# Dilated attention: the projections read h's tokens class by class as the moving operand, instead of their writers sorting them

### What does this kernel compute?

```python
DILATED_GROUPS = ((128, 1), (512, 4), (2048, 16))

h = rmsnorm_2(x, norm1_g[l])
proj = h @ w_in[l]
qkv = proj[..., :QKV_COLS].reshape(B, S, 3, N_DIL, ATTN_HEADS_PER_GROUP, HEAD_DIM)
for g, (window, dilation) in enumerate(DILATED_GROUPS):
    q = partial_rope(qkv[:, :, 0, g], positions)
    k = partial_rope(qkv[:, :, 1, g], positions)
    o, lse = dilated_attention(q, k, qkv[:, :, 2, g], window, dilation)

def dilated_attention(q, k, v, window, dilation):
    # the tokens are split into `dilation` residue classes; in each class a band
    # of span window//dilation, on blocks of 128 queries that see their own and the previous block
    def strided(t):
        t = jnp.pad(t, pad).reshape(B, L_pad, dilation, H, Dh).transpose(0, 2, 1, 3, 4)
        return t.reshape(B, dilation, nb, BLK, H, Dh)
    qs = strided(q * (Dh ** -0.5))
    kb = with_prev(strided(k))
    vb = with_prev(strided(v))
    s = jnp.einsum('brnqhd,brnkhd->brnhqk', qs, kb)
    s = jnp.where(mask, s, -jnp.inf)
    m = jnp.max(s, axis=-1, keepdims=True)
    p = jnp.exp(s - m)
    den = jnp.sum(p, axis=-1)
    lse = m[..., 0] + jnp.log(den)
    o = jnp.einsum('brnhqk,brnkhd->brnqhd', p, vb) / den
```

### What does the change do?

`feature_tiles` gets the dilation. Where it is over 1, the moving operand is a view of `h` that takes the tokens of one class after another: with `dil` 4 every 4th element (16 bytes apart), 256 of each of two classes; with `dil` 8 every 8th (32 bytes apart), 128 of each of four. A tile's half is now half of the classes instead of half of the tokens. The number and size of the matmuls is the same. The bank then holds the tokens in sorted order: the additions on VectorE and the copies on ScalarE read and write contiguously, and the two multiplications on VectorE read their tables (`COSR`, `SINR`) with the stride instead.

```diff
+        def classes(x, dil, half):
+            return x.rearrange("p (l r) -> p r l", r=dil)[:, half * dil // 2:(half + 1) * dil // 2, :]
+        def by_class(x, n):
+            return x.rearrange("p (r l) -> p r l", r=n)
-        def feature_tiles(pe, u, ks, src, bank, waits, ready, after=lambda n: None, by_half=False):
+        def feature_tiles(pe, u, ks, src, bank, waits, ready, after=lambda n: None, by_half=False, dil=1):
...
-                mm3(ps[:, bank + n, :], lambda a, k: w(a, k, m * P, P),
-                    lambda b, k: src[b][:, k, half * HALF:(half + 1) * HALF], ks, n == 0).then_inc(ready.sem, 1)
+                if dil == 1:
+                    mm3(ps[:, bank + n, :], lambda a, k: w(a, k, m * P, P),
+                        lambda b, k: src[b][:, k, half * HALF:(half + 1) * HALF], ks, n == 0).then_inc(ready.sem, 1)
+                else:
+                    mm3(by_class(ps[:, bank + n, :], dil // 2), lambda a, k: w(a, k, m * P, P),
+                        lambda b, k: classes(src[b][:, k, :], dil, half), ks, n == 0).then_inc(ready.sem, 1)
...
-                        o = self.v_features(j).rearrange("p (r l) -> p l r", r=self.dil)
-                        nc.scalar.activation(o[:, half * HALF // self.dil:(half + 1) * HALF // self.dil, :],
-                                             ps[:, n, :].rearrange("p (l r) -> p l r", r=self.dil),
+                        nc.scalar.activation(self.v_features(j)[:, half * HALF:(half + 1) * HALF], ps[:, n, :],
                                              ACT.Copy).then_inc(act_a.sem, 1)
...
+                parts = (lambda x: x) if dil == 1 else (lambda x: by_class(x, dil // 2))
...
+                        table = lambda x: x[:, sl] if dil == 1 else classes(x, dil, half)
...
-                        nc.vector.scalar_tensor_tensor(out=rt[:, :], in0=ps[:, n, :], scalar=sc, in1=COSR[:, sl],
+                        nc.vector.scalar_tensor_tensor(out=parts(rt[:, :]), in0=parts(ps[:, n, :]), scalar=sc, in1=table(COSR),
                                                        op0=ALU.mult, op1=ALU.mult).then_inc(dv.sem, 1)
...
-                        nc.vector.scalar_tensor_tensor(out=rp[:, :], in0=rp[:, :], scalar=sc, in1=SINR[:, sl],
+                        nc.vector.scalar_tensor_tensor(out=parts(rp[:, :]), in0=parts(rp[:, :]), scalar=sc, in1=table(SINR),
                                                        op0=ALU.mult, op1=ALU.mult).then_inc(dv.sem, 1)
...
-                            o = X[:, 2 * j + hh, :].rearrange("p (r l) -> p l r", r=dil)[:, half * HALF // dil:(half + 1) * HALF // dil, :]
                             pr = slice(HD * hh, HD * hh + HD)
-                            last = nc.vector.tensor_tensor(o, rt[pr, :].rearrange("p (l r) -> p l r", r=dil),
-                                                           rp[pr, :].rearrange("p (l r) -> p l r", r=dil), ALU.add)
+                            last = nc.vector.tensor_tensor(X[:, 2 * j + hh, sl], rt[pr, :], rp[pr, :], ALU.add)
...
-                                  lambda n: [(dve_a, self.da + 4 * (k - 1) + n + 1)] if k else [], pe_a)
+                                  lambda n: [(dve_a, self.da + 4 * (k - 1) + n + 1)] if k else [], pe_a, dil=self.dil)
...
-                    feature_tiles(e, u, KT, H, 0, lambda n: [(dve_a, self.da + 4 + n + 1)], pe_a)
+                    feature_tiles(e, u, KT, H, 0, lambda n: [(dve_a, self.da + 4 + n + 1)], pe_a, dil=self.dil)
```

### Where does the old version spend its time?

How to read it: one execution, slowest core, us unless ns; L and a number is a source line. 1 busy time by engine, 2 the same in 40 slices (tenths; PEclk the granted TensorE clock), 3 DMA queues, 4 the chain that set the end, 5 groups by cost and what they waited for, 6 DMA issues and landing times.

```text
span 4193.6 us, 44645 instructions
## 1 busy us (share of the span) xinstructions
PE 3910.2 (93%) x17787; PEld 3225.9 (77%) x17787; DVE 1627.0 (39%) x2522; ACT 841.7 (20%) x1326; POOL 950.9 (23%) x356
## 2 busy tenths in 40 slices
PE   6749999999999999999799999999989999999999
PEld 5637788778877888888578677777868877888887
DVE  5682353502324433333744244434641322231224
ACT  3112121232224111111310111111322222111111
POOL 0221201032221433333311011111212213223231
PEclk9869999999999999999878578677989999999999
DMA  2021200112222111111311001000322121111111
GB/s 88 16 38 61 71 11 26 41 50 65 75 95 82 51 50 50 41 49 41 122 34 36 21 26 36 31 31 27 101 93 65 60 81 46 50 50 50 50 47 54
DMA packets 156825, 221.12 MB, mean 53 GB/s; under 512 B 17584, under 2 KB 130828, under 8 KB 155548
## 3 DMA queue, kind: packets, MB, share of 16 engines
q1 hardware_dynamic: 129100, 157.74, 12.0%
q10 hardware_dynamic: 25296, 55.14, 3.7%
q0 software_dynamic: 2304, 6.49, 0.4%
HBM read 186.59 MB, written 30.61 MB: 52 GB/s over the span
## 4 chain that ended last, share of the span: by engine, by line
PE 74%; issue 9%; DVE 3%; POOL 1%; ACT 0%; DMA 0%; ACTq 0%; DVEq 0%; POOLq 0%
PE ps L254 58%; PE ps L1923 4%; PE ps L650 3%; PE ps L1947 3%; PE ps L1922 2%; PE ps L1938 1%; POOL wlo L246 1%; PE ps L1745 1%; PE ps L1722 1%; PE ps L287 0%; DVE big L421 0%; PE ps L1736 0%; DVE V L1857 0%; DVE PT L1873 0%; ACT whi L238 0%
## 5 line engine op out<-in xcount | busy, mean ns | idle before, releaser
L246 POOL TENSOR_TENSOR wlo<-raw,whi 128x2048 fp32r<-128x2048 f32 x150 | 703.0, 4687 | 2171.5 <-ACT whi L238 2171.5
L254 PE MATMUL ps<-h_hi,whi 128*128 128x512 f32 x2672 | 1052.5, 394 | 36.4 <-POOL wlo L246 9.0
L254 PE MATMUL ps<-h_lo,whi 128*128 128x512 f32 x2672 | 1049.2, 393 | 0.0
L254 PE MATMUL ps<-h_hi,wlo 128*128 128x512 f32 x2672 | 1048.4, 392 | 0.0
L254 PEld LDWEIGHTS ps<-h_hi,whi 128*128 128x128 f32 x2672 | 508.3, 190 | 147.2 <-issue 30.2
L254 PEld LDWEIGHTS ps<-h_hi,wlo 128*128 128x128 f32 x2672 | 507.5, 190 | 106.8
L254 PEld LDWEIGHTS ps<-h_lo,whi 128*128 128x128 f32 x2672 | 508.3, 190 | 105.3
L238 ACT ACTIVATE whi<-raw 128x2048 fp32r<-128x2048 f32 x150 | 287.0, 1913 | 1436.1 <-PE ps L254 1277.9
L942 DVE TENSOR_TENSOR big<-big,ps 128x512 f32<-128x512 f32 x432 | 296.0, 687 | 255.6 <-PE ps L254 255.2
L254 PE MATMUL ps<-whi,f_hi 128*128 128x512 f32 x864 | 337.4, 390 | 9.5 <-DVE big L942 9.5
L254 PE MATMUL ps<-wlo,f_hi 128*128 128x512 f32 x864 | 336.7, 390 | 0.0
(11 more groups left out here) (315 smaller groups left out, 4995.1 us busy)
## 6 DMA issues: line engine op xcount, KB each, us to landing
raw<-in_w_in_dram SPq DMA_DIRECT2D x57, 1024.0 KB, 5.2
raw<-in_w_ff_dram SPq DMA_DIRECT2D x32, 1024.0 KB, 5.3
raw<-in_w_ffn_gate_dram SPq DMA_DIRECT2D x11, 1024.0 KB, 5.3
raw<-in_w_ffn_up_dram SPq DMA_DIRECT2D x11, 1024.0 KB, 5.3
raw<-in_w_ffn_down_dram SPq DMA_DIRECT2D x11, 1024.0 KB, 4.9
yt<-y_keep ACTq DMA_DIRECT2D x20, 512.0 KB, 4.1
raw<-in_w_out_dram SPq DMA_DIRECT2D x8, 1024.0 KB, 5.0
x_keep<-big ACTq DMA_DIRECT2D x2, 4096.0 KB, 11.1
```

What stands on the lines that cost most here:

```text
L246: nc.gpsimd.tensor_tensor(wlo[c % 2][:, :], raw[c % 2][:, :], whi[c % 2][:, :].bitcast(F32), ALU.subtract).then_inc(s_lo.sem, 1)
L254: last = nc.tensor.matmul(out_, lhs(a, k), rhs(b, k), start=(k == 0 and n == 0), stop=(k == ks - 1 and n == 2))
```

### What were the times without the change?

| what | value |
|---|---|
| time before, median of 3 runs | 4192.96 us (4179.34 to 4198.88) |
| profiled execution, its own time | 4195.36 us |
| its span | 4193.6 us, 44,645 instructions |
| PE busy | 3910.2 us (93%) |
| PEld busy | 3225.9 us (77%) |
| DVE busy | 1627.0 us (39%) |
| ACT busy | 841.7 us (20%) |
| POOL busy | 950.9 us (23%) |
| chain that ended last, by engine | PE 74%, issue 9%, DVE 3%, POOL 1% |
| chain, the line of `mm3` (L254) | 58% |
| granted clock, mean | 0.917 |

### What did the forecast say?

The prediction took TensorE at full clock as the bound in the four dilated stages with classes: 4193 + 810 (strided reads) - 5 (waits), about 5000 us, range 4440 to 5080; faster 0.03, same 0.08, slower 0.89.

### Did it help?

New time over old: 1.058, so slower.

The changed kernel takes 4435.76 us (median of 4 runs, 4431.52 to 4438.85), against 4195.41 us for the kernel before (4 runs, 4179.34 to 4198.88). The ratio is 1.058, with a 95% interval of 1.0551 to 1.061: slower by 5.8%. The profiled spans are 4435.8 and 4193.6 us, a difference of 242.2 us.

The account below looks back on a forecast made before the run.

Parts of the forecast that it names:

- Where the work stood: Four dilated stages with classes: TensorE bounds them at full clock; strided writes end almost no wait, gain at best 5 to 8 us.
- The price of a strided column: TensorE's 1,152 matmuls reading h with a stride: 1.8 ns a column, 0.93 us instead of 0.227 each, +810 us.
- The alternative of 1.0 ns a column: Same strided matmuls: if weight load and matmul shared one read in turn, 1.0 ns a column, +345 us, 4540 us.
- The bare doubling: Same strided matmuls: their time merely doubles, giving 4450 us; no chance of its own was given.
- The rule on lines of SBUF: TensorE's strided reads of h: a stride leaving one fp32 in each 16-byte line pays a penalty; no size given.
- Contention: Rival set for a follow-up run: VectorE's strided table reads take SBUF from TensorE; clearly over 4195, up to 4436 us; no chance given.

### Why the prediction had the direction right and the size wrong

**The main cause.** The kernel is 5.8% slower because TensorE's 1,152 matmuls of the dilated projections read `h` with gaps between the columns, and at the full granted clock such a matmul of 512 columns takes 0.460 us (16 bytes apart) or 0.431 us (32 bytes apart) instead of 0.2267 us. With TensorE reading in order again and all else as changed, the time was 4194.98 us, ratio 0.9996 to the kernel before (0.9983 to 1.0009): no measurable loss is left.

**The sum.** It nearly closes on the traces. By the paces at the full clock, 576 x (0.460 - 0.2267) = 134.4 us at dilation 4 and 576 x (0.431 - 0.2267) = 117.7 us at dilation 8 make 252 us. From its first start to its last, the 288 projection matmuls of a stage took 66.5, 67.6, 67.3 and 67.8 us before and 132.2, 132.2, 124.0 and 124.0 us after, 243.2 us more. The 9 us between the two sums go off because the first 6 to 13 matmuls of each stage ran at half the clock already before (0.426 us each), where the stride adds little. Another 1.7 us go off because TensorE waits less for ScalarE's copies (2.8 us, it was 4.5 us). That leaves 241.5 us; the spans differ by 242.2 us.

**Where the work stood: right.** The prediction said that TensorE's matmuls bound these stages at the full clock, that the writers' strided writes end almost no wait, and that therefore next to nothing could be gained. The kernel with the changed writers and TensorE reading in order, the same time as before, agrees with that. The prediction overlooked, though, that VectorE gains nothing even for itself: its additions fell from 1079 to 687 ns, its multiplications rose from some 690 to some 1070 ns, since the stride moved from the additions' results to the multiplications' tables, and its busy time went from 1627.0 to 1629.1 us.

**The price of a strided column: mis-sized by two, and this is the step that failed.** The prediction took 1.8 ns a column, because strided weight loads come every 0.24 us for 128 columns (1.87 ns each) and VectorE's strided addition gave about the same. It forecast 0.93 us a matmul, +0.70 us each, +810 us and about 5000 us. Its reading of the load was right: with the same loads in front of matmuls of 128 columns instead of 256, each still took 0.24 us, so the load sets that pace by itself. But a moving operand doesn't pay the price of a load. It measured 0.431/512 = 0.84 to 0.460/512 = 0.90 ns a column, half of it, and +0.20 to +0.23 us a matmul. Two other mechanisms agreeing on a number is no measurement of the third.

**Its other cases.** The alternative of 1.0 ns a column, by which a strided weight load and its matmul take turns, needed some 0.18 us for a load with a matmul of 128 columns (0.24 us less 128 columns at 0.2267/512 us); 0.24 us was measured, so it fell. Its sum was off as well: 512 x 1.0 ns is 0.29 us more a matmul, so some 330 us and 4520 us, not 345 and 4540. The bare doubling, which the prediction set at 4450 us without a reason, came nearest, and that is luck and not a mechanism that was foreseen. Its 261 us became 252 us by the measured paces, and the starts of the stages at half the clock took 9 us more, which the prediction had left out by taking full speed throughout. So the time fell just under the range's 4440 us.

**The rule on lines of SBUF: the direction held, the threshold didn't.** The prediction named the Trainium skill's page "SBUF — State Buffer" (section "Door 1: The DMA port swizzle", its note on cachelines), which states that consecutive accesses within a line of 16 bytes keep full bandwidth, that two hits a line are needed, and that each access that crosses to a new line pays. By that, columns 8 bytes apart, and two neighbours out of every four columns, which both take two values from a line, should have kept the rate. The runs differ, and they decide: 8 bytes apart took 0.45 us, 12 bytes 0.45, pairs 0.45, 16 bytes 0.460, 32 bytes 0.431, 64 bytes 0.43; runs of four neighbours (a full 16 bytes), of eight and of 128 took 0.23 us. So here two float32r columns out of 16 bytes aren't enough, and columns 8 bytes apart, which touch half as many lines, cost as much as columns 16 bytes apart. Of the views that were run, those made of four or more neighbours kept nearly the full rate, and all others went at about half of it. Runs of three, and runs of four that don't fill one line, weren't run. Why the pace is a little better with 32 and 64 bytes than with 8 to 16 is open; an exchange of views between the stages, in which 16 bytes took 0.460 us and 32 bytes 0.431 us in each, shows only that it goes with the distance, not with the shape of the view or with the stage.

**Contention: not it.** That VectorE's new strided reads take SBUF from TensorE was a rival. With strided tables and `h` in order, a matmul took 0.2267 us; with the tables read contiguously and `h` strided by 32 bytes, 0.431 us, the same as with both strided.

### What carries over to other kernels?

Where TensorE is the bound, leave the sorting of a layout to an engine with time to spare: VectorE's strided additions cost 0.4 us each here and TensorE waited for none of them in these stages, while the same order taken in the moving operand cost 0.2 us in each of 24 matmuls a tile. If a moving float32r operand has to be gathered, gather runs of at least four neighbours; pairs were as dear here as single elements. And price a strided operand from a row in which the same operand of the same engine is strided, or give the range room for a factor of two in either direction.

### What was not expected of the hardware?

- The pace of a strided moving operand hardly follows TensorE's clock. Contiguous, a matmul took 0.2267 us at a granted clock of 1.00 and 0.426 us at 0.50; with 16 bytes between columns it took 0.460 and 0.466 us, with 32 bytes 0.431 and 0.432 us. So the stride costs much at 2.4 GHz and little at 1.2 GHz: with all 1,152 matmuls at the lower level it would have cost some 26 us in place of 252 (an estimate from these paces). Why the strided pace stays is open.
- Columns 16 bytes apart (0.460 us) are slower than 32 or 64 bytes apart (0.431 and 0.43 us).
- A strided weight load (32 bytes apart) takes 0.24 us for 128 columns whether the matmul streams 128 or 256 columns: about twice the time a column that a strided moving operand takes.
